# A gated DeltaNet layer on 8 cores: recurrence one chunk behind the keys in two joined stages, its last chunk in the next projection's first unit, branch copies one unit behind

### What is the reference?

```python
def gated_delta_rule(q, k, v, g, beta):
    ...
    L = jnp.where(strict, jnp.einsum('bnhid,bnhjd->bnhij', kb, k) * decay, 0.0)
    T = lax.linalg.triangular_solve(L + eye, eye, lower=True, unit_diagonal=True)
    ...
    def step(state, xs):
        u_c, w_c, q_c, k_c, a_c, d_c = xs
        v_new = u_c - jnp.einsum('bhcd,bhde->bhce', w_c, state)
        o_c = (jnp.einsum('bhcd,bhde->bhce', q_c, state)
               + jnp.einsum('bhij,bhje->bhie', a_c, v_new))
        state = state * d_c[..., None, None] + jnp.einsum('bhcd,bhce->bhde', k_c, v_new)
        return state, o_c
...
def token_mixers(h, ...):
    ...
    y_attn = o_attn.astype(h.dtype) @ w_branch[:ATTN_Q_WIDTH]
    y_dn = o_dn.astype(h.dtype) @ w_branch[ATTN_Q_WIDTH:]
    merged = jax.nn.sigmoid(gate_a) * y_attn + jax.nn.sigmoid(gate_d) * y_dn
    return merged @ w_out
```

### What was edited?

- Keys and recurrence: in the joined stages of blocks 0 and 1 (`LAGGED`), the keys of the first chunk and the turns of the second come ahead of the first levels, and steps 1 to 3 take the recurrence of the chunk before. The recurrence of the last chunk goes between the matmuls of the next projection stage's first unit.
- Levels: in all three joined stages the levels of the first chunk leave the end of the projection stage for the joined stage.
- Buffers: the kept keys and values have one more place (`KEPT`), and two temporaries change places in memory to make room.
- Other orders: the loads of x go ahead of the loads of two kept units; the adaLN rows are kept before the second high part of a step, and the second modulation comes after the last low parts.
- Branches: their products rotate over four banks and not two, and the high and low parts of a merged unit are made after the next unit's merge.

```diff
--- before.py
+++ after.py
@@ -47,7 +47,7 @@
 BASE = 32
 NBASE = P // BASE
 NC = NT * DN_HEADS
-KEPT = NT + 1
+KEPT = NT + 2
 GCK = 32 + NC
 OT = OWN // P
 UW = 1024
...
@@ -343,6 +344,9 @@
 
     def all_heads(img):
         return img[:, :, :, :].rearrange("p t h n -> p (t h) n")
+
+    def branch_bank(i, half):
+        return half_bank((0, 1, MERGE, CHAIN)[i % 4], half)
 
     def fill_bank(j):
 
@@ -397,7 +401,9 @@
 
     N_COND, N_CONSTS = 4, 6
     NORM_PARTS = (range(0, 3), range(3, 6), range(6, KD))
+    LAST_CHUNK_AT = (0, 3, 6)
     NORM_SLOTS = ((0,), (1, 2), (3, 4), (5, 6))
+    LAGGED = (0, 1)
 
 
     FILL_SPLIT = G_FILL + 2
...
@@ -584,13 +590,12 @@
                 if b:
                     load_slab(2 * SLABS * b)
                     load_slab(2 * SLABS * b + 1)
-                load_for(n + KVT)
-                load_for(n + KVT + 1)
-
                 sp.wait_ge(unit_done, KVT * (b + 1))
                 sp.wait_ge(ba_prod, b + 1)
                 load_x(b + 1, 0, 4)
                 load_x(b + 1, 4, 8)
+                load_for(n + KVT)
+                load_for(n + KVT + 1)
                 load_for(n + KVT + 2)
                 for k in range(2, 2 * SLABS):
                     load_slab(2 * SLABS * b + k)
...
@@ -865,11 +870,7 @@
                     if u:
                         channel_tanh(n - 1, block_channel(n - 1), BLK)
                     gate_step(b, u)
-                if b:
-                    keep_x(NT * (b - 1))
                 channel_tanh(KVT * b + KVT - 1, block_channel(KVT * b + KVT - 1), BLK)
-                if b:
-                    keep_x2(NT * (b - 1))
 
             def keys_squares(b, t):
 
...
@@ -878,14 +879,14 @@
                 if c:
                     act.wait_ge(k_ssq, c)
...
             def keys_decayed(b, t):
                 c = NT * b + t
-                if c > NT:
-
-                    act.wait_ge(kv_prod, c - NT)
+                if c >= KEPT:
+
+                    act.wait_ge(kv_prod, c - KEPT + 1)
                 for h in range(DN_HEADS):
                     last = act.activation(ck_kd[:, c % KEPT, h, :], m(KEYS)[:, h, :], ACT.Copy, scale=g_ed[:, b, t, h:h + 1])
                 last.then_inc(kd_ready, 1)
...
@@ -893,9 +894,9 @@
             def values_scaled(b, t):
                 c = NT * b + t
                 act.wait_ge(tok_turned, 2 * c + 2)
-                if c > NT:
-
-                    act.wait_ge(z_prod, c - NT)
+                if c >= KEPT:
+
+                    act.wait_ge(z_prod, c - KEPT + 1)
...
@@ -964,20 +965,38 @@
 
             def stages_c_b(b):
                 c = NT * b
-                for t in range(NT):
-                    keys_squares(b + 1, t)
-                    keys_decayed(b + 1, t)
+                behind = 1 if b in LAGGED else 0
+                if behind:
+                    keys_squares(b + 1, 0)
+                    keys_decayed(b + 1, 0)
+                    decays_and_values(b + 1, 0)
+                    norm_high(b + 2, 0)
+                    keys_squares(b + 1, 1)
+                    keys_decayed(b + 1, 1)
+                    values_scaled(b + 1, 1)
+                keep_x(c)
+                keep_x2(c)
+                if behind:
+                    keep_x(c + 1)
+                    keep_x2(c + 1)
+                for t in range(behind, NT):
+                    if not (behind and t == 1):
+                        keys_squares(b + 1, t)
+                        keys_decayed(b + 1, t)
                     if t < NT - 1:
                         keep_x(c + t + 1)
-                    decays_and_values(b + 1, t)
+                    if behind and t == 1:
+                        decay_ratios(b + 1, 1)
+                    else:
+                        decays_and_values(b + 1, t)
                     if t and b + 2 < NB:
                         norm_high(b + 2, NORM_SLOTS[t][0])
                     if t < NT - 1:
                         keep_x2(c + t + 1)
+                    if t % 2:
+                        keep_rows(ADA_FIRST + 2 * (b + 1) + t // 2)
                     if b + 2 < NB:
                         norm_high(b + 2, NORM_SLOTS[t][-1])
-                    if t % 2:
-                        keep_rows(ADA_FIRST + 2 * (b + 1) + t // 2)
                 if b + 2 < NB:
                     norm_high(b + 2, KD - 1)
 
...
@@ -1121,10 +1140,16 @@
             act.wait_ge(dn_saved, OT)
             act.activation(oD_hi[:, :, :], oD[:, :, :], ACT.Copy).then_inc(oT_high, 1)
 
+
+            def merged_high(i):
+                act.wait_ge(mg_full, i + 1)
+                act.activation(mg_hi[:, i, :], br_m[:, i % 2, :], ACT.Copy).then_inc(mg_high, 1)
+
             for i in range(KD):
                 high(G_BRANCH + i + 2)
-                act.wait_ge(mg_full, i + 1)
-                act.activation(mg_hi[:, i, :], br_m[:, i % 2, :], ACT.Copy).then_inc(mg_high, 1)
+                if i:
+                    merged_high(i - 1)
+            merged_high(KD - 1)
 
             for i in range(KD):
                 high(G_OUT + i + 2)
...
@@ -1370,11 +1397,7 @@
                         gate_step(b, u)
                     if u:
                         silu(n - 1, block_channel(n - 1), BLK)
-                if b:
-                    merge_t(NT * (b - 1))
                 silu(KVT * b + KVT - 1, block_channel(KVT * b + KVT - 1), BLK)
-                if b:
-                    merge_u(NT * (b - 1))
                 if b < NB - 1:
                     norm_mean(b + 1)
 
...
@@ -1467,14 +1490,38 @@
                     if k:
                         norm_low(b, k - 1)
 
+            def first_step_alone(b):
+
+                c = NT * b
+                keys_norms(b + 1, 0)
+                norm_slot(b + 2, 0, 0)
+                keys_norms(b + 1, 1)
+                merge_t(c)
+                merge_u(c)
+                key_products(b + 1, 0)
+                merge_t(c + 1)
+                merge_u(c + 1)
+
+            def last_chunk(c):
+                residual(c)
+                new_values(c)
+                update_state(c)
+
             def stages_c_b(b):
                 c = NT * b
-                residual(c)
-                for t in range(NT):
+                behind = 1 if b in LAGGED else 0
+                if behind:
+                    first_step_alone(b)
+                else:
+                    residual(c)
+                    merge_t(c)
+                    merge_u(c)
+                for t in range(behind, NT):
                     if t:
-                        residual(c + t)
-                    keys_norms(b + 1, t)
-                    new_values(c + t)
+                        residual(c + t - behind)
+                    if not (behind and t == 1):
+                        keys_norms(b + 1, t)
+                    new_values(c + t - behind)
                     if t < NT - 1:
                         merge_t(c + t + 1)
                     key_products(b + 1, t)
@@ -1482,15 +1529,15 @@
                         modulation(ADA_FIRST + 2 * (b + 1))
                     if t:
                         norm_slot(b + 2, t, 0)
-                    update_state(c + t)
+                    update_state(c + t - behind)
                     if t < NT - 1:
                         merge_u(c + t + 1)
                     norm_slot(b + 2, t, 1 if t else 0)
-                modulation(ADA_FIRST + 2 * (b + 1) + 1)
                 if b + 2 < NB:
                     norm_scale(b + 2, KD - 1)
                     norm_low(b + 2, KD - 2)
                     norm_low(b + 2, KD - 1)
+                modulation(ADA_FIRST + 2 * (b + 1) + 1)
 
             stage_a(0)
             stage_b_alone(0)
...
@@ -1646,20 +1693,26 @@
             dve.tensor_tensor(oD_lo[:, :, :], oD[:, :, :], oD_hi[:, :, :].bitcast(fp32), ALU.subtract).then_inc(oT_ready, 1)
             dve.wait_ge(gate_open, 1)
             dve.wait_ge(fill_kept, N_FILL)
+
+            def merged_low(i):
+                dve.wait_ge(mg_high, i + 1)
+                dve.drain()
+                dve.tensor_tensor(mg_lo[:, i, :], br_m[:, i % 2, :], mg_hi[:, i, :].bitcast(fp32), ALU.subtract
+                                  ).then_inc(mg_ready, 1)
+
             for i in range(KD):
                 low(G_BRANCH + i + 2)
                 dve.wait_ge(unit_done, G_BRANCH + i + 1)
                 if i >= 2:
                     dve.wait_ge(mg_high, i - 1)
                 dve.drain()
-                dve.tensor_tensor(br_a[:, :], half_bank(i % 2, 0), gates[:, 2 * i, :], ALU.mult)
-                dve.tensor_tensor(br_d[:, :], half_bank(i % 2, 1), gates[:, 2 * i + 1, :], ALU.mult).then_inc(br_used, 1)
+                dve.tensor_tensor(br_a[:, :], branch_bank(i, 0), gates[:, 2 * i, :], ALU.mult)
+                dve.tensor_tensor(br_d[:, :], branch_bank(i, 1), gates[:, 2 * i + 1, :], ALU.mult).then_inc(br_used, 1)
                 dve.drain()
```

(81 more changed lines are left out.)

### Where does the old version spend its time?

One profiled execution on the slowest core, in us unless ns is written; L12 is line 12 of the kernel. 1 busy time (PEld: TensorE's weight loads), 2 busy tenths in 40 slices (PEclk: granted clock), 3 DMA queues, 4 the chain that ended last, 5 costly groups with the idle time before them and its releaser, 6 DMA issues.

```text
span 1008.7 us, 15208 instructions; the slowest of 8 cores (989.0 to 1008.7 us)
## 1 busy us (share of the span) xinstructions
PE 795.2 (79%) x5651; PEld 686.4 (68%) x5651; DVE 525.8 (52%) x1128; ACT 422.9 (42%) x960; POOL 199.2 (20%) x255
## 2 busy tenths in 40 slices
PE   1239948981989949799497975589987899999997
PEld 0117825771766737577396764479877799999997
DVE  2055754373573655646535568712256565555554
ACT  2145647243452445523344533443333354444442
POOL 1000001581105811068000124234410000000000
PEclk9569976996798979989697977878998989999999
DMA  8808773535533446325540322142344435555553
GB/s 248 279 1 275 246 250 95 178 125 128 207 92 122 184 115 234 90 84 188 129 143 27 131 75 63 52 116 83 90 133 135 146 111 183 188 183 176 185 190 104
DMA packets 65003, 145.88 MB, mean 145 GB/s; under 512 B 31264, under 2 KB 32416, under 8 KB 62880
## 3 DMA queue, kind: packets, MB, share of 16 engines
q1 hardware_dynamic: 64352, 144.86, 45.1%
q10 hardware_dynamic: 576, 0.04, 0.0%
HBM read 132.29 MB, written 12.58 MB: 144 GB/s over the span
## 4 chain that ended last, share of the span: by engine, by line
PE 48%; DVE 14%; issue 10%; ACT 9%; DMA 9%; POOLq 4%; SPq 3%; DVEq 2%; POOL 1%; ACTq 0%
PE ps L1780 22%; PE ps L2216 6%; PE ps L1901 6%; DMA w_raw<-in_wstream 3%; POOLq L455 2%; DVE acc L1301 2%; POOLq L458 2%; DVE tmp_c L456 2%; DVE xs L1209 2%; DVE inv_c L459 1%; DMA img_u<-scratch_u 1%; DMA kept_lo<-w_lo 1%; PE ps L2032 1%; PE ps L1892 1%; PE ps L1749 1%
## 5 line engine op out<-in xcount | busy, mean ns | idle before, releaser
L1780 PE MATMUL ps<-h_hi,w_hi 128*128 128x256 f32 (+2 forms) x800 | 267.5, 334 | 23.5 <-DVE w_lo L1170 14.2
L1780 PE MATMUL ps<-h_lo,w_hi 128*128 128x256 f32 (+2 forms) x800 | 261.9, 327 | 0.0
L1780 PE MATMUL ps<-h_hi,w_lo 128*128 128x256 f32 (+2 forms) x800 | 261.3, 327 | 0.0
L1780 PEld LDWEIGHTS ps<-h_hi,w_hi 128*128 128x128 f32 x800 | 160.2, 200 | 40.0 <-DVE w_lo L1170 14.3
L722 ACT ACTIVATE w_hi<-w_raw 128x1024 fp32r<-128x1024 f32 x120 | 126.5, 1055 | 109.7 <-PE ps L1780 47.4
L1170 DVE TENSOR_TENSOR w_lo<-w_raw,w_hi 128x1024 fp32r<-128x1024 f32 x100 | 122.3, 1224 | 89.8 <-ACT w_hi L722 89.7
L1780 PEld LDWEIGHTS ps<-h_hi,w_lo 128*128 128x128 f32 x800 | 159.9, 200 | 10.9
L1780 PEld LDWEIGHTS ps<-h_lo,w_hi 128*128 128x128 f32 x800 | 160.4, 201 | 10.0
L1301 DVE SCALAR_TENSOR_TENSOR acc<-cin,taps,acc 128x512 f32<-128x512 f32 (+1 forms) x108 | 83.5, 773 | 8.0 <-ACT acc L791 2.5
L456 POOL TENSOR_TENSOR tmp_c<-nt_c,inv_c 64x31 f32<-64x31 f32 (+15 forms) x93 | 56.1, 604 | 49.8 <-ACT inv_c L830 24.0
L786 ACT ACTIVATE cin<-ps 128x512 f32<-128x512 f32 x32 | 19.1, 597 | 109.7 <-PE ps L1780 50.0
(11 more groups left out here) (307 smaller groups left out, 1484.4 us busy)
## 6 DMA issues: line engine op xcount, KB each, us to landing
w_raw<-in_wstream SPq DMA_DIRECT2D x120, 512.0 KB, 4.4
ada_slab<-in_ada_w SPq DMA_DIRECT2D x32, 512.0 KB, 5.2
w_hi<-kept_hi SPq DMA_DIRECT2D x24, 512.0 KB, 4.8
w_lo<-kept_lo SPq DMA_DIRECT2D x24, 512.0 KB, 5.7
xs<-in_x SPq DMA_DIRECT2D x8, 1024.0 KB, 12.6
ada_buf<-in_ada_w SPq DMA_DIRECT2D x8, 1024.0 KB, 23.3
xt<-in_x_tok SPq DMA_DIRECT2D x12, 512.0 KB, 5.5
kept_hi<-w_hi SPq DMA_DIRECT2D x8, 512.0 KB, 3.2
```

The source lines that it names most:

```text
L1780: last = pe.matmul(dst, w, (lo if part == 1 else hi)(k), start=(first and k == kk[0] and part == 0), stop=(final and k == kk[-1] and part ...
```

### How fast was the old version?

| | kernel before |
|---|---|
| time, median of 3 | 1009.86 us (1009.75 to 1010.06) |
| profiled execution, its own time | 1010.43 us |
| span of its slowest core (core 2) | 1008.7 us |
| spans of the 8 cores | 989.0 to 1008.7 us |
| TensorE (PE) busy | 795.2 us, 79% |
| VectorE (DVE) busy | 525.8 us, 52% |
| ScalarE (ACT) busy | 422.9 us, 42% |
| GpSimd (POOL) busy | 199.2 us, 20% |
| moved by DMA | 145.88 MB, mean 145 GB/s |

### What did the forecast say?

TensorE was taken as bound by the DMA of the inverse images in the first two joined stages and ahead of the last projections, 44.3 us; 8 + 10 + 3 = 21 us of 1009.9 gave 989 us, range 978 to 1003.

### Faster or slower?

New time over old: 1.0053, so slower.

The changed kernel takes 1015.6 us (median; before 1009.86 us). The ratio to the kernel before is 1.0053, 95% interval 1.0036 to 1.0071: slower by half a per cent, where 989 us was forecast. Some executions of every kernel, the one before too, run with the cores of one die at a lower granted clock and take longer; the times of the experiments are medians without them. The profiled execution has a span of 1013.9 us, again on core 2. The first two fences are parts of its page: the head with the busy times, and two rows of the 40 slices.

The account below looks back on a forecast made before the run.

Parts of the forecast that it names:

- the last projection stage: End of the projection stage ahead of the last joined stage: query units no longer stand behind the inverse images; 8 us won.
- the two lagged stages: First two joined stages: 3 us kept in each wait for images, plus adaLN rows and last chunk; net 5 us each, 10 in all.
- the branches: Branch units wait 3.2 us for VectorE's copies; four banks take that wait: 3 us won.
- The start: First two joined stages: key work fills TensorE's wait for images, x lands some 5 us behind them; 3 us kept each.
- this way to slower: First two joined stages: late x and row slabs hold levels back over 10 us each, last chunk added; 1014 us, slower 0.06.
- The nine microseconds of work in the wait: First two joined stages: first key chunk's turns, Grams and row sums and second's turns go into the wait, some 9 us each.
- The last chunk: Next projection stage's first unit: takes 3.3 us more TensorE work, which fills that unit's stalls.
- The adaLN rows: First two joined stages: rows kept earlier give back most of a 4.0 us wait in each.
- the 4 us: Last joined stage: the levels moved out of the projection stage come back interleaved, at some 4 us of TensorE.

### Why was the prediction wrong?

The forecast was 989 us, as a sum of 8 us from the last projection stage, 10 us from the two lagged stages and 3 us from the branches. The kernel takes 1015.6 us. The main cause is the lag: the order of the first two joined stages in which the keys of the first chunk come ahead of the first levels, the recurrence goes one chunk behind the keys, and its last chunk goes into the next projection stage. With the lag alone undone and all else of the change kept, the kernel takes 989.6 us. So the lag costs 25 to 26 us, and the rest of the change wins 20 us on the 1009.9 us of before. That the forecast and this kernel share a number is chance; the terms don't match.

**The lagged stages: forecast 5 us won in each, measured 7.3 and 8.0 us lost.** From the second unit of one projection stage to the second unit of the next, with the joined stage between them, the median core takes 133.5 and 130.7 us, and took 126.2 and 122.7 before. Against the kernel with no lag the loss is 14.7 and 11.4 us. It has three parts.

- *The start.* I reckoned that TensorE would do keys while it waits for the images, that x would land only some 5 us behind them, and that 3 us would be kept. The new order puts two transfers ahead of the levels: weight slabs for TensorE's row sums, and the fresh block x for VectorE, with ScalarE behind it. The first part of x landed 7.1 and 7.8 us behind the images (median of the cores), and 9.8 us behind them on core 2, where VectorE stood 13.8 us on it. From the start of ScalarE's turn of the inverse to level x pass 21.5 and 20.9 us; in the kernel with no lag it is 12.5 us, and there level x starts as the images land. I had named this way to slower, levels held back by over 10 us in each stage, and given it a chance of 0.06; they are 9 us later. With x scaled after the levels of the first two chunks the kernel took 1006.7 us; with the row sums also after them, 1000.6 us. So the two transfers cost 15 us of the 26.
- *The stretch behind.* The step that failed is that work moved into a wait shortens what is left. From the first level x to the turn of the third key chunk the median core takes 27.9 us before, 29.0 us with no lag and 28.7 us after, though on core 2 the rows count 268, 256 and 202 matmuls in it. Two sets of levels stand bare, each level waiting for a copy of the one before. The granted clock of this stretch on core 2 was 0.76 before and 0.71 with no lag, and it is 0.52 in the changed kernel. Its clock fell to 0.50 (1.2 GHz) at 241.3 us, in a run of short pieces of work and waits, and stayed there for 34 us; without the lag the low level ended after 24 us, at 248.8 us. The nine microseconds of work in the wait bought nothing here. With x and the row sums out of the way they bought 1.9 and 2.4 us of this stretch (27.2 and 27.0 us against 29.0 and 29.4 with no lag).
- *The last chunk.* I counted 3.3 us for it in the next first unit and let the stalls hide it. From the first to the second unit pass 13.0 us in each stage, and 9.3 and 10.7 us with no lag: 3.7 and 2.3 us, and they are paid in full. The steps that remain in the joined stage give nothing back for it (24.1 and 24.4 us to its end, 23.8 with no lag).

The first part is shown by runs. The other two are read from the traces of the same runs: no run undoes the last chunk's place alone, and none tells what in the stretch is the lower clock and what is the chain of copies.

TensorE: Matmul & The Clock Gate, a page of the Trainium skill, has a case like the second part in its section on HAM oscillation (HAM is what gates TensorE's clock): bursts of matmuls shorter than the waits for data between them are throttled again with each wait. The trace agrees in the low clock, 0.52 in the changed kernel and 0.57 with x and the row sums later. It differs in two things: the waits here are for copies, and on core 2 the clock didn't go up and down with them but stayed at 0.50 for 34 us.

The place of x in the queue matters as I had reckoned. With x loaded behind the weights of the two kept units again, the changed kernel took 1028.8 us, 13 us more, 5.0 and 4.8 us of it in the two stages, and on core 2 the wait for x grew from 13.8 to 19.7 us. DMA: Bandwidth & Descriptors, in the Trainium skill, says under Queues, rings and completion order that each DMA engine takes the descriptors of a ring in the ring's order. That x lands later by what is put ahead of it agrees. The new load order also won 4 us ahead of the first lagged stage: 184.9 us to it with the old order and 180.5 us with the new one. I had no term for that.

**The adaLN rows: forecast most of a 4.0 us wait in each stage, and right.** The wait for them fell to 1.5 us on core 2. From the turn of the third key chunk to the next projection stage the time falls from 27.5 to 24.1 and 24.4 us, and to 23.8 us with no lag. It is 3 us in each stage, and the start of the same stage swallowed it. No run undoes this order alone.

**The last projection stage: forecast 8 us won, measured 0.** I had the query units begin 12.8 us earlier and the levels come back in the joined stage, interleaved, at 4 us. The query units did begin 12.6 us earlier (core 2, from the second unit of the same stage), but waits for their weights, 1.1 to 5.9 us from core to core, took some back, and the way to the last joined stage became 9.9 us shorter (median of the cores). The first step of that stage grew from 10.2 to 19.8 us: the levels stand in a row there too, and the granted clock over that step is 0.53 where it was 0.82 on core 2. With these levels put back the kernel takes 1015.1 us, the same as with the change. The mis-sized term is the 4 us, which measured 9.6 us.

**The branches: forecast 3 us, measured 7 to 9 us in their stretch.** The mechanism was right and the size too small. From the branches to the FFN the median core takes 65.6 us before and 56.7 us after. With two banks again and the high and low parts of a unit made in its own turn, it takes 65.9 us; that whole kernel, in two runs, is only 4 to 5 us slower than the changed one, and its interval is 14 us wide. I had counted the 3.2 us of waits for the copies alone. The wait for the last low part ahead of the output projection also fell, from 3.4 to 0.6 us, and one behind it grew by 1.1 us: TensorE stands idle 4.9 us less in all (12.0 to 7.1 us). The rest is that it is busy 2 to 4 us less for the same matmuls, at a granted clock that differs from kernel to kernel.

### What carries over to other kernels?

Before work is moved into a wait, ask what that work itself waits for. In lists of fixed order, one transfer at the head holds all that follows: here two loads cost 15 us, in waits of 12.5 and 20.7 us that were to be filled. Filling a wait pays only if the stretch behind it is bound by that work. Where a chain of small matmuls and copies sets the time, taking the dense work from beside it left the chain about as long as it was here, with most of it at half the clock. And when a change has several parts, price each: this one held 20 us of gain under 26 us of loss.

### What did the runs show of the hardware?

The granted clock stayed low through work with gaps, not only through idle time. On core 2 of the kernel before, with the levels and dense steps behind them, the clock was back at 1.0 (2.4 GHz) 10.9 us after the images had ended the wait (249.2 to 260.1 us). In the changed kernel TensorE had worked since 228.4 us, with gaps. Its clock rose to 1.0 for 3.4 us at 237.9 us, fell again, and came back only at 275.4 us, 27 us after the first level. Median over the cores, the time at 0.50 between the first level x and the turn of the third key chunk was 10.2 us before, 17.2 us with no lag and 25.1 us after.

The images landed 10.4 to 10.7 us after ScalarE had turned the inverse (first joined stage, median of the cores), before, after and with no lag alike. x landed later by what was put ahead of it: with 2 MB of weights in front, its first part came 14.4 us behind the images and not 7.1 us.
